# The sample rows' projection products between the prompt's attention steps

**Trace summary.** The page is one execution under the profiler, slowest core; times in us unless marked ns, Lnnn a source line. Parts: engine busy times, 40 slices in busy tenths (PEclk is TensorE's granted clock), DMA queues, the critical chain, the costliest instruction groups (busy, mean ns, idle before and its releaser), DMA issues.

```text
span 1232.0 us, 16177 instructions
## 1 busy us (share of the span) xinstructions
PE 1198.4 (97%) x6101; PEld 526.6 (43%) x6102; DVE 349.4 (28%) x932; ACT 195.4 (16%) x519; POOL 161.1 (13%) x382
## 2 busy tenths in 40 slices
PE   8999999999999999999999999999999999999997
PEld 4444456646434343434344443434343434243433
DVE  3234367615222121213222221212121212131313
ACT  4211366513001010101010000101010101010100
POOL 0041312101220201102020202020202011020000
PEclk9999999999999999999999999999999999999999
DMA  9613344893999999999999999999999999999995
GB/s 298 261 48 118 139 138 143 308 377 147 393 424 421 427 428 425 428 428 429 429 428 429 429 427 430 428 427 429 429 427 428 429 428 427 430 428 428 428 425 225
DMA packets 57118, 448.66 MB, mean 364 GB/s; under 512 B 10593, under 2 KB 12018, under 8 KB 31218
## 3 DMA queue, kind: packets, MB, share of 16 engines
q1 hardware_dynamic: 57032, 448.05, 88.1%
q10 hardware_dynamic: 42, 0.01, 0.0%
HBM read 442.00 MB, written 4.86 MB: 363 GB/s over the span
## 4 chain that ended last, share of the span: by engine, by line
PE 72%; DMA 22%; issue 2%; DVE 1%; SPq 1%; POOL 1%; ACT 1%; ACTq 0%; POOLq 0%; DVEq 0%
DMA arena<-in_w_gate_up 21%; PE psum L1974 21%; PE psum L2027 18%; PE psum L1696 10%; PE psum L1943 7%; PE psum L1821 3%; PE psum L2044 3%; PE psum L1988 1%; PE psum L1994 1%; DMA arena<-out_diff_v_s 1%; PE psum L1800 1%; PE psum L1732 1%; PE psum L1960 1%; PE psum L1671 1%; PE psum L2013 1%
## 5 line engine op out<-in xcount | busy, mean ns | idle before, releaser
L1974 PE MATMUL psum<-arena 128*64 128x512 f32 x2048 | 451.9, 597 | 16.5 <-DMA arena<-in_w_gate_up 16.4
L1974 PEld LDWEIGHTS psum<-arena 128*64 128x64 f32 x2048 | 148.3, 138 | 315.5 <-issue 315.2
L2027 PE MATMUL psum<-arena 128*64 128x512 f32 x992 | 216.4, 594 | 0.7
L1494 DVE TENSOR_SCALAR arena<-psum 128x256 f32<-128x256 f32 x64 | 26.8, 419 | 394.4 <-PE psum L1974 394.4
L2027 PEld LDWEIGHTS psum<-arena 128*64 128x64 f32 x992 | 75.6, 137 | 130.6 <-issue 128.9
L1696 PE MATMUL psum<-arena 128*128 128x512 f32 x288 | 129.0, 602 | 1.4 <-DVE arena L1123 1.4
L1060 ACT ACTIVATE arena<-arena 128x256 f32<-128x256 f32 x64 | 26.7, 418 | 592.0 <-DVE arena L1494 592.0
L753 POOL COPY arena<-arena 128x6 f32 (+1 forms) x16 | 3.0, 187 | 696.6 <-PE psum L2027 693.0
L2044 PE MATMUL psum<-arena 128*128 128x512 f32 x192 | 92.8, 621 | 0.0
L1943 PEld LDWEIGHTS psum<-arena 128*128 128x128 f32 x720 | 81.5, 192 | 12.2 <-issue 12.2
L1943 PE MATMUL psum<-arena 128*128 128x128 f32 x720 | 84.4, 276 | 0.0
(11 more groups left out here) (267 smaller groups left out, 794.0 us busy)
## 6 DMA issues: line engine op xcount, KB each, us to landing
arena<-in_w_gate_up SPq DMA_DIRECT2D x124, 2048.0 KB, 24.9
arena<-in_w_down SPq DMA_DIRECT2D x62, 2048.0 KB, 22.2
arena<-in_w_in SPq DMA_DIRECT2D x5, 2048.0 KB, 13.0
arena<-in_w_gate_up SPq DMA_DIRECT2D x8, 1024.0 KB, 13.6
arena<-in_cache_fox_k SPq DMA_DIRECT2D x8, 512.0 KB, 4.6
arena<-in_cache_diff_k SPq DMA_DIRECT2D x8, 512.0 KB, 5.9
arena<-in_cache_fox_v SPq DMA_DIRECT2D x8, 512.0 KB, 6.4
arena<-in_cache_diff_v SPq DMA_DIRECT2D x8, 512.0 KB, 7.6
```

Of the source, the lines that this page charges most:

```text
L1494: nc.vector.tensor_scalar(tg[n % 2], H[:, 0:512:2], 7.0, None, ALU.min).then_inc(glu_ready, 1)
L1974: last = mm(banks[n][half], XT[u][:, k, half], piece_slot(s[x])[:, c0:c0 + 512], start=(k == 0), stop=(k == 7), skip_group_check=True)
L2027: last = mm(banks[hf][half], actT[:, 4 * i + c, half], w, start=False, stop=(i == 1 and c == 3), skip_group_check=True)
```

**Timings so far.**

- median of three runs: 1232.88 us
- the profiled execution's own time: 1233.77 us
- its span: 1232.0 us
- PE busy: 1198.4 us (97%)
- DVE, ACT, POOL busy: 349.4, 195.4, 161.1 us
- read from memory: 442.00 MB, 363 GB/s over the span
- chain that ended last: PE 72%, DMA 22%, issue 2%

**Computes.**

```python
fq, fk, fv, ff, dq, dk, dv = split(rms(h) @ w_in)          # prompt: META + 256 rows; sample: 8 x 16 rows
fq, fk = rms(fq), rms(fk);  dq, dk = rope(rms(dq)), rope(rms(dk))
logf = log_sigmoid(ff + b_forget);  c = cumsum(logf)
o_fox  = softmax(fq @ fk.T / 8 + c_q - c_k, causal) @ fv
o_diff = rms((softmax(dq1 @ dk1.T / 8) - lam * softmax(dq2 @ dk2.T / 8)) @ dv) * 0.8
h = x + concat(o_fox, o_diff) @ w_out
y = h + moe(rms(h))                                        # top 4 of 32 experts, 402 MB of weights read
# sample rows attend to 16 meta rows, 256 cached rows of their batch, 16 new rows
# outputs: y, and the new k, v, logf of prompt and sample
```

**Modification.** The six units of tile 3 leave the first loop and are put behind it (numbers N1 to N1+5). `feed()` issues one of their products; it is called three times in each of the 18 passes of the prompt's loop, so unit N1+n ends in pass (8n+7)//3 - 2. The filler matmuls of that loop go. The scores of prompt steps use one pair of banks and not two; banks 2 and 3 take the products. The head norms of these units are woven into the loops of ACT, DVE and POOL, with POOL's power for the square root. There are five cache buffers and four `v3`; a cache buffer has one semaphore for keys and values together. `oT`, `w_out`, the tables and the probabilities lie in other ring slots, and the loads are ordered anew.

```diff
-LOG_UNIT = 4
+LOG_UNIT = 3
-        oT = at3(hn0, 8, 3 * P)
+        oT = at3(0, 8, 3 * P)
+        W_OUT_AT = [PIECE_W + D * k for k in range(4)] + [3 * D] + [hn0 + D * k for k in range(3)]
+        V3_AT = (a0 + 9344, a0 + 10368, a0 + 7296, a0 + 8320)
-        cache = [at((12 + 2 * i) * SLOT_W, 4096)... for i in range(2)]
+        CACHE_SLOT = (3, 2, 5, 7, 6)
+        cache = [piece_slot(s)... for s in CACHE_SLOT]
...
-        units = [... for t in (1, 2, 3)]
+        units = [... for t in (1, 2)]
         units += [(bi, *BLOCKS[bi][1:], 0) for bi in META_BLOCKS]
-        units += [(5, *BLOCKS[5][1:], t) for t in (1, 2, 3)]
+        units += [(5, *BLOCKS[5][1:], t) for t in (1, 2)]
+        N1 = len(units)
+        units += [(bi, *BLOCKS[bi][1:], 3) for bi in (0, 3, 2, 4, 1, 5)]
+        FEED = 3
+        ends = {N1 + n: (8 * n + 7) // FEED - 2 for n in range(6)}
+        z_turn_at = {N1: 3, N1 + 1: 5, N1 + 2: 9, N1 + 3: 11}
...
         def S_pair(i):
-            return psum[:, 1024 * (i % 2):1024 * (i % 2 + 1)]...
+            return psum[:, 0:1024]...
... SyncE
             for u, (bi, kind, g, t) in enumerate(units):
+                if u >= N1:
+                    sp.wait_ge(z_done, u + 1)
+                    if bi == 0: load_w_out(4, 1)
+                    elif bi == 3: load_cache(0, "k"); load_cache(0, "v")
+                    elif bi == 2: load_cache(1, "k"); load_cache(1, "v")
+                    elif bi == 4: ...
+                    elif bi == 1: load_w_out(0, 4)
...
+            load_cache(2, "k")
             for i in range(2):
                 sp.wait_ge(s_store[i], 16 * stores_on(NU, i))
             sp.wait_ge(s_vout, 16 * 4)
             sp.wait_ge(meta_v, 4)
             load_v3(0)
+            load_cache(2, "v")
+            load_w_out(5, 3)
+            sp.wait_ge(maxed, NP)
+            load_cache(3, "k")
+            load_cache(3, "v")
+            sp.wait_ge(mixed, NP)
+            load_v3(1)
+            sp.wait_ge(zero_ready, 6)
+            load_v3(2)
+            load_v3(3)
+            sp.wait_ge(mix_copied, copy_no[NP - 1])
+            load_cache(4, "k")
+            load_cache(4, "v")
+            for b in (5, 6, 7):
+                sp.wait_ge(mixed, NP + 2 * (b - 5) + 2)
+                load_v3(b - 1)
+                load_cache(b, "k")
+                load_cache(b, "v")
...
... TensorE
+            def products(u, ks, then={}):
+                ...
+                    last = mm(z_bank(u), hnT[:, k, r0:r0 + n], wv[:, k], start=(k == 0), stop=(k == 7))
+            def feed():
+                if fed[0] == 8 * (NU - N1):
+                    return
+                u, k = N1 + fed[0] // 8, fed[0] % 8
+                fed[0] += 1
+                if k == 0 and u < N1 + 2:
+                    pe.wait_ge(zT_copied, N_P1)
+                elif k == 0:
+                    free_z(u - 2)
+                products(u, (k,))
             def turn_cache(s):
                 b, g = s // 2, s % 2
-                pe.wait_ge(s_ck[b % 2], 32 * (b // 2 + 1))
+                pe.wait_ge(s_cache[b % 5], CACHE_IN * (b // 5 + 1))
...
-            for i in range(-1, NP):
-                if NP < i + 3:
+            cum_cached()
+            for i in range(-2, NP):
+                if NP <= i + 3:
                     turn_cache(i + 3 - NP)
                 scores(i + 2)
-                if i == -1:
-                    turn_cache(0)
+                feed()
                 if i - 3 in rows_no:
-                    if i % 2 == 0 and i < NP - 2:
-                        keep_busy(banks[5][:, 0:P], P, 1 + (i % 4 == 2))
                     turn_out(i - 3)
                 if i >= 0:
                     turn_probs(i)
+                for u in z_turn_at:
+                    if z_turn_at[u] == i:
+                        turn_z(u)
+                feed()
                 if i >= 1:
                     mix(i - 1)
+                feed()
```

More of the change, by code:

```diff
@@ L154, in build @@
         pT = [at3(a0 + 14560 + 384 * i, 3, 128) for i in range(2)]
[L155 to L159, removed]
+        probs2 = [at3(6 * PIECE_W + 544 * i, 2, NKEY_P) for i in range(3)]
+        pT2 = [at3(6 * PIECE_W + 1632 + 768 * i, 2, 384) for i in range(2)]
+        o_rows_of = {"p": at(6 * PIECE_W + 3680, P), "s": at(hn0 + 3072, P)}
+        T1 = [at3(7 * PIECE_W + 544 * p, 2, NKEY_P) for p in range(4)]
+        T0 = [at3(7 * PIECE_W + 2176 + 288 * p, 2, META + P) for p in range(4)]
+        TD = [at(7 * PIECE_W + 3328, META + P), at(7 * PIECE_W + 3472, NKEY_P)]
         assert a0 + 15328 <= 53200
@@ L164, in build @@
         zn = at(t0 + 512, 512)
[L165 to L169, removed]
+        zg = at(t0 + 1536, 512)
+        zo = [at(t0 + 2304, 512), at(6 * PIECE_W + 3168, 512)]
+        rb = at(t0 + 2816, 512)
+        gains = at3(t0 + 3328, 4, HD)
+        lamv = at3(t0 + 2048, 4, HD)
         rot = at(t0 + 3584, 256).rearrange("p (t c h) -> p t c h", t=4, c=2)
@@ L175, in build @@
         xs = [at(14 * SLOT_W + 1024 * t, 1024) for t in range(4)]
-        cache = [at((12 + 2 * i) * SLOT_W, 4096).rearrange("p (s t n) -> p s t n", s=4, t=2) for i in range(2)]
+        CACHE_SLOT = (3, 2, 5, 7, 6)
+        cache = [piece_slot(s).rearrange("p (s t n) -> p s t n", s=4, t=2) for s in CACHE_SLOT]
+        CACHE_IN = 16 * 4
         nc_p = at(nc0, NKEY_P)
@@ L237, in build @@
         ring_in = [sem(f"ring_in{i}") for i in range(RING)]
-        s_ck, s_cv = [sem("s_ck0"), sem("s_ck1")], [sem("s_cv0"), sem("s_cv1")]
-        s_v3 = [sem("s_v3_0"), sem("s_v3_1")]
+        s_cache = [sem(f"s_cache{i}") for i in range(5)]
+        s_v3 = [sem(f"s_v3_{i}") for i in range(4)]
         s_lfc, s_lfn, s_lfout = sem("s_lfc"), sem("s_lfn"), sem("s_lfout")
@@ L319, in free_zo @@
                     eng.wait_ge(s_store[o % 2], 16 * stores_on(u, o % 2))
-        def last_of(bi):
-            return max(i for i, x in enumerate(units) if x[0] == bi) + 1
+        N_P1, V_P1 = upto(is_n, N1), N1 - upto(is_n, N1)
         def o_before(u, parity):
@@ L475, in load_cache, with load_w_out @@
                                  io[name + kv][0, b].rearrange("(t p) h d -> p t (h d)", p=P)
-                                 ).then_inc((s_ck if kv == "k" else s_cv)[i], 16)
+                                 ).then_inc(s_cache[i], 16)
             def load_v3(b):
                 for g, name in enumerate(("fox_v_s", "diff_v_s")):
-                    sp.dma_start(v3[b % 2][META:META + NEW, g], out[name][0, b].rearrange("i h d -> i (h d)")
-                                 ).then_inc(s_v3[b % 2], 16)
-            for u, (bi, kind, g, t) in enumerate(units):
+                    sp.dma_start(v3[b % 4][META:META + NEW, g], out[name][0, b].rearrange("i h d -> i (h d)")
+                                 ).then_inc(s_v3[b % 4], 16)
+            def load_w_out(k0, n):
+                sp.dma_start(at(W_OUT_AT[k0], D * n).rearrange("p (k n) -> p k n", k=n),
+                             io["w_out"][0, P * k0:P * (k0 + n)].rearrange("(k p) n -> p k n", p=P)).then_inc(s_wout, 16)
+            for u, (bi, kind, g, t) in enumerate(units):
+                if u >= N1:
+                    sp.wait_ge(z_done, u + 1)
+                    if bi == 0:
+                        load_w_out(4, 1)
+                    elif bi == 3:
+                        load_cache(0, "k")
+                        load_cache(0, "v")
+                    elif bi == 2:
+                        load_cache(1, "k")
+                        load_cache(1, "v")
+                    elif bi == 4:
+                        sp.wait_ge(ncs_ready, 1)
+                        for b in range(BATCH_D):
+                            sp.dma_start(TS[:, b], ncs[8 * b:8 * b + 8].unsqueeze(1).to_broadcast([8, NEW, NKEY_S])
+                                         ).then_inc(s_spread, 16)
+                    elif bi == 1:
+                        load_w_out(0, 4)
                 r0, n = TILES[t]
@@ L534, in _, with load_piece @@
             load_v3(0)
[L535 to L549, removed]
-            sp.dma_start(before, io["before"][:, :]).then_inc(s_bef, 16)
+            load_cache(2, "v")
[16 more added lines that the diff above has]
+                load_cache(b, "v")
+            sp.wait_ge(mixed, NP + 8)
+            load_v3(7)
+            sp.dma_start(before, io["before"][:, :]).then_inc(s_bef, 16)
+            def load_piece(s):
+                sp.dma_start(piece_slot(s), piece_src(0, s - LEAD)).then_inc(ring_in[s], 16)
+            load_piece(7)
+            sp.wait_ge(mixed, NP + 10)
+            load_piece(6)
             sp.wait_ge(kc_g, 2 * BATCH_D)
@@ L554, in _ @@
             sp.dma_start(y[:, 2], io["x_sample"].rearrange("b i n -> (b i) n")).then_inc(s_xr, 16)
[L555 to L558, removed]
+            sp.wait_ge(mixed, NP + 12)
+            load_piece(3)
+            sp.wait_ge(maxed, NA - 1)
+            load_piece(4)
+            sp.wait_ge(mixed, NP + 14)
+            load_piece(2)
```

(213 more changed lines are left out.)

150 lines of the change are left out of this document (75 added, 75 removed).

**Predicted.** TensorE was taken to bound the kernel where the change acts, but not fully, with gaps and filler in the prompt's attention. 1232.9 - 5 (attention) + 2.5 (late caches) = 1230.4 us, 1223.5 to 1239 in 8 of 10 cases.

**Outcome.** New time over old: 1.009, so slower.

The changed kernel takes 1244.46 us (median of four runs, 1243.13 to 1247.89) against 1232.97 us: a ratio of 1.009, 95% interval 1.007 to 1.011. It is 11.5 us slower, where 2.5 us faster was forecast. The profiled execution took 1243.13 us, the least of the four; its span is 1241.4 us.

What follows compares the result with a forecast made beforehand.

Steps and rivals of the forecast that it cites:

- TensorE's attention steps become nearly gapless with three products in each, 5 us gained: Prompt's attention: moved products replace about 2.5 us of filler and about 2.5 us of idling, gain 5 us.
- The 42 us of products leave the projection stage and cost nothing there: Projection stage to prompt's attention: six units of 7.06 us move, costing as much between the attention steps.
- The sample steps lose 2 us to the caches, at batch 7: Sample steps: caches 2 to 7 load late, so turning batch 7's keys waits for them; loss about 2 us.
- 43.5 - 41.6: Batch 7's keys: turned 43.5 us after step 14 begins, against 41.6 us in the kernel before.
- bytes at 343 GB/s: Sample steps: caches 2 to 7 and three eighths of w_out, 14.2 MB, take 41.4 us at this rate.
- What attention loses reaches the end: Expert stage: its weight stream restarts after the output projection, so attention's gain or loss reaches the end undiminished.
- The strongest way to the slower side: First sample steps: late value store, its reload and caches behind starve them 8 to 10 us, giving 1237 us; slower 0.27.
- the prediction's sum: Whole kernel: 1232.9 us, less 5 gained in attention, plus 2.5 lost in sample steps, gives 1230.4 us.

Runs made afterwards that it cites:

- the early turning: Changed kernel with the last prompt q unit turned one unit earlier, right behind the meta products: 1236.20 us, ratio 1.0021 to the kernel before.

**Why the prediction was wrong.**

The main cause of the 11.5 us is a wait in the projection stage that the prediction did not look for. With the sample units gone from the first loop, only two wide units follow the meta units where three did. A wide unit is eight products, 7.1 us in all. The turning of the meta rows' keys then comes one unit too early: TensorE waits 6.5 us for the chain ACT, DVE, POOL, which itself began 6.1 us late because the meta value copy needed an output buffer that TensorE released a unit later. With that release moved one unit forward, and nothing else, the kernel took 1236.20 us, 8.3 us less, and the wait was 0.75 us.

Point by point:

- *TensorE's attention steps become nearly gapless with three products in each, 5 us gained.* Right: from 126 to 197 us the trace has no idling before any group of TensorE, where the kernel before idled and ran fillers. Step 14 began 4.0 us later than before; less the long wait (6.5 us), the slow clock behind it (2.2 us) and 0.9 us more of short waits for POOL (1.35 us near 58 us, against 0.45 us near 81 us before), that is 5.5 us gained. Of these, 1.1 us are not the change's: the first unit took 8.80 us in the profiled execution before, at a granted clock of 0.81, and 7.11 us after, where it began 0.6 us later. Some 4.4 us are left.
- *The 42 us of products leave the projection stage and cost nothing there.* This step failed. The units that leave were also the cover under which the other engines finished the meta rows: their leaving cost the wait of 6.5 us and the 2.2 us of slow clock behind it, terms that the sum had at nothing. The prediction summed TensorE's time and took the rest of the stage to stay as packed as it was.
- *The sample steps lose 2 us to the caches, at batch 7.* This failed too: the place was wrong and the size too small. The wait was 5.8 us and came at batch 3; with the slow clock behind it (2.6 us), and 2.0 us less in the other steps, the way from step 14 to the output projection grew by 6.4 us. (The working gave 43.5 - 41.6, about 2 us; the sum then took 2.5.) The estimate took the bytes of all caches against the last deadline; the first deadline behind the late start binds, with the values of cache 2 and 1.57 MB of output weights queued ahead. The DMA page of the Trainium skill (DMA: Bandwidth & Descriptors, Queues, rings and completion order) says that descriptors of a queue are consumed in ring order on each DMA engine; the trace agrees, as the last part of cache 3 landed 14.84 us after its issue behind those loads, where the median for the eight loads of that array is 7.4 us. With the output weights moved behind the caches, cache 3 was no longer waited for.
- *Bytes or order?* The prediction argued by bytes at 343 GB/s. With the output weights alone moved the kernel took 1242.66 us, 1.8 us less and not clear of the spread, as the wait went on to cache 4, which stood in SyncE's queue behind a reload that waited for POOL. With cache 4 ahead of that reload too, the waits for caches in a profiled execution went from 3.4 us in one piece to 2.7 us in three. So the order has a part, and no run parts it from the bytes.
- *The clock.* It was not in the sum. Behind both long waits the granted clock was at half (0.61 on average from 117.7 to 124 us, 0.50 from 219.3 to 225 us), which by the traces cost about 2.2 and 2.6 us: the four products behind the first at 5.79 against 3.63 us, the step behind cache 3 at 5.75 against 3.11 us in the kernel with fillers. With fillers put into the two waits, whose ends stay where they are, the kernel took 3.9 us less. The Trainium skill (TensorE: Matmul & The Clock Gate, Part 1) has the clock gated to 1.2 GHz by default and released by activity; these traces agree, 0.50 behind the waits and 1.00 again after some us of matmuls.
- *What attention loses reaches the end.* Right to within 1 us: the output projection began 10.4 us later and the span grew by 9.4 us; with the early turning it began 7.7 us sooner than that and the span shrank by 7.0 us.
- *The strongest way to the slower side* named the late reload and the caches, with 1237 us. The caches were one of the two causes, of about the size it got in the trace (5.8 + 2.6 us), but not through the reload: SyncE stood only 0.8 us for the value store, and what held cache 3 were the loads ahead of it. The other cause was not seen.

With the earlier release, the output weights behind the caches and cache 4 ahead of the reloads, the kernel takes 1233.84 us against 1233.62 of the kernel before: nothing gained, where the prediction's sum was 1230.4. In its profiled execution (1231.24 us) step 14 begins 4.5 us earlier than before, 1.7 of it the first unit's clock, and the sample steps are 1.6 us longer: the sum of the prediction, in small. Why the median has none of it is not settled, but the runs point to the clock. The five of its ten executions with a mean granted clock of 0.995 or more have a median of 1232.07 us, the five with 0.993 or less 1235.01 us; of the 13 of the kernel before beside it, 12 had 0.995 or more. Where the slower executions lost the clock is not known, as one execution of each kernel was profiled. One place is seen: the turning near 58 us now waits 1.4 us for POOL (before, 1.3 us of the gates' products stood ahead of the answering turning, and it did not wait), and behind this wait the clock was at half in four of seven profiled executions of the changed kernel and its edits. There the unit behind it took 8.5 to 8.8 us in place of 7.1. Busy time from 60 to 62 us with the early turning alone, the clock being the third number from the end:

```profile
60.00:62.00 2.00, 2.00 (x3) 0.94 (x4) 0.11 (x1) 0.00 (x0) 1.81 (x2) 0.50 0.00 0
```

and with all three edits (the earlier release, the output weights behind the caches, cache 4 first), where it stayed up behind the same wait:

```profile
60.00:62.00 2.00, 2.00 (x5) 0.98 (x6) 0.28 (x1) 0.00 (x0) 1.65 (x2) 1.00 0.00 0
```

**What to carry to other kernels.**

Work that leaves a stage takes its cover with it: before moving it, list what other engines finished under it, and how long that chain is from the release that starts it, not from where it looks ready. Where loads move behind a late start, check each deadline in turn, the first one first, with everything that the queue holds ahead of it, the waits of the issuing engine included. A wait of TensorE of some us costs more than its length, as the next products can run at half clock.

**What the runs showed of the hardware.**

A wait of 6.5 us and one of 5.8 us were each followed by a stretch at 1.2 GHz, worth 2.2 and 2.6 us by the traces; filling both waits gave 3.9 us back. More of a surprise was the scatter behind short waits: behind a wait of 1.4 us the clock was at half in four of seven profiled executions and at 1.00 in three, and 2.5 us (for cache 4) was followed by a turning of 1.97 us where 1.04 to 1.09 us is usual, while 1.61 us for cache 5 was not (1.09 us). Changes of 0.3% cannot be read from one execution of such a kernel.
